# Stick-breaking attention: the last three units of a pair ahead of the next pair's first scores on TensorE, and their weights ahead of its exponents on ScalarE

## The edit

Both loops over pairs are reordered, and nothing else. On TensorE, tail_units of the pair before moves ahead of first_scores of the next pair; values of the pair before stays behind both. On ScalarE, the weights of units 2, 3 and 4 of the pair before move ahead of the exponents of the next pair. VectorE's and GpSimd's lists stay as they are.

```diff
             first_scores(0)
             for pair in range(KC + 1):
+                if pair:
+                    tail_units(pair - 1)
                 if pair + 1 < KC:
                     first_scores(pair + 1)
                 if pair:
-                    tail_units(pair - 1)
                     values(pair - 1)
                 if pair < KC:
                     head_units(pair)
...
             exponentials(0)
             logarithms(0)
             for pair in range(KC + 1):
-                if pair + 1 < KC:
-                    exponentials(pair + 1)
                 if pair:
                     for u in (2, 3, 4):
                         weights(pair - 1, u)
                 if pair + 1 < KC:
+                    exponentials(pair + 1)
                     logarithms(pair + 1)
                 if pair:
```

## What the kernel has to compute

```python
def stick_breaking_core(q, k, v):
    seq = q.shape[2]
    scale = q.shape[-1] ** -0.5
    qf, kf, vf = q.astype(F32), k.astype(F32), v.astype(F32)
    outs = []
    for start in range(0, seq, QBLK):
        end = start + QBLK
        z = jnp.einsum('bhtd,bhsd->bhts', qf[:, :, start:end], kf[:, :, :end]) * scale
        earlier = jnp.arange(end)[None, :] < jnp.arange(start, end)[:, None]
        log_keep = jnp.where(earlier, jax.nn.log_sigmoid(-z), 0.0)
        csum = jnp.cumsum(log_keep, axis=-1)
        log_w = jax.nn.log_sigmoid(z) + (csum[..., -1:] - csum)
        w = jnp.where(earlier, jnp.exp(log_w), 0.0)
        outs.append(jnp.einsum('bhts,bhsd->bhtd', w, vf[:, :, :end]))
    return jnp.concatenate(outs, axis=2).astype(v.dtype)
```

## Baseline

| | |
|---|---|
| time, median of 3 runs | 3067.48 us (3067.04 to 3067.65) |
| the profiled execution | 3069.12 us, span 3067.5 us |
| granted TensorE clock, mean | 0.918 of full speed |
| TensorE busy, whole span | 2670.8 us (87%) |
| stick-breaking stage, in the timeline | about 177 to 347 us from the start |
| 243 to 263 us: TensorE, VectorE, ScalarE, GpSimd busy | 17.80, 10.11, 11.13, 2.32 of 20 us, clock 1.00 |
| ScalarE table load, each (two in a pair) | 1.28 us |
| ScalarE copy of bank 7 to acth, each | 0.58 to 0.60 us |
| ScalarE weights of units 0 and 1 together | 1.06 to 1.09 us |
| TensorE, values of a pair | 2.37 us at 256.50, 4.00 us at 237.41 |

### One profiled run, no edit

One profiled execution on the slowest core, in us unless ns is written; L12 is line 12 of the kernel. 1 busy time (PEld: TensorE's weight loads), 2 busy tenths in 40 slices (PEclk: granted clock), 3 DMA queues, 4 the chain that ended last, 5 costly groups with the idle time before them and its releaser, 6 DMA issues.

```text
span 3067.5 us, 33921 instructions
## 1 busy us (share of the span) xinstructions
PE 2670.8 (87%) x12612; PEld 2105.0 (69%) x12612; DVE 1419.1 (46%) x2045; ACT 1056.3 (34%) x1489; POOL 202.7 (7%) x229
## 2 busy tenths in 40 slices
PE   7979797779989688899997999979797888799998
PEld 5855676568878567674475887768574666588876
DVE  5764388485552544233545333242525544523323
ACT  2245322225551244243433333123323554333311
POOL 1101111010000100000001000010000111100001
PEclk8989998989999889897897999989878999899999
DMA  6720375232222122220011222223210000122222
GB/s 242 267 76 1 113 254 195 83 110 96 99 93 103 62 71 69 69 83 1 1 62 55 96 96 96 90 68 97 71 62 14 16 19 14 43 94 96 96 83 75
DMA packets 178671, 262.88 MB, mean 86 GB/s; under 512 B 8232, under 2 KB 127904, under 8 KB 178592
## 3 DMA queue, kind: packets, MB, share of 16 engines
q1 hardware_dynamic: 156608, 194.00, 19.2%
q0 software_dynamic: 15232, 58.72, 5.4%
q10 hardware_dynamic: 6752, 9.09, 0.9%
HBM read 255.51 MB, written 2.10 MB: 84 GB/s over the span
## 4 chain that ended last, share of the span: by engine, by line
PE 75%; DVE 13%; ACT 6%; issue 4%; POOL 1%; DMA 1%; DVEq 0%; ACTq 0%; SPq 0%; POOLq 0%
PE ps L666 20%; PE ps L667 20%; PE ps L668 19%; PE ps L1136 2%; PE ps L1236 2%; PE ps L1216 2%; PE ps L778 1%; PE ps L820 1%; DVE macc L1873 1%; ACT pnt_h L1748 1%; DVE pnt_l L1860 1%; DVE nst L2365 1%; PE ps L1056 1%; DVE wlo L1856 1%; ACT whi L1361 1%
## 5 line engine op out<-in xcount | busy, mean ns | idle before, releaser
L1856 DVE TENSOR_TENSOR wlo<-raw,whi 128x2048 fp32r<-128x2048 f32 x180 | 412.2, 2290 | 822.8 <-ACT whi L1361 822.5
L666 PE MATMUL ps<-acth,wlo 128*128 128x512 f32 x1696 | 672.2, 396 | 38.6 <-DVE actl L1860 27.0
L667 PE MATMUL ps<-actl,whi 128*128 128x512 f32 x1696 | 669.1, 395 | 0.0
L668 PE MATMUL ps<-acth,whi 128*128 128x512 f32 x1696 | 667.9, 394 | 0.0
L1361 ACT ACTIVATE whi<-raw 128x2048 fp32r<-128x2048 f32 x180 | 343.7, 1910 | 709.3 <-PE ps L668 709.3
L666 PEld LDWEIGHTS ps<-acth,wlo 128*128 128x128 f32 x1696 | 324.6, 191 | 109.8 <-issue 42.0
L668 PEld LDWEIGHTS ps<-acth,whi 128*128 128x128 f32 x1696 | 324.0, 191 | 68.5
L667 PEld LDWEIGHTS ps<-actl,whi 128*128 128x128 f32 x1696 | 324.3, 191 | 67.4
L666 PE MATMUL ps<-whi,hid_l 128*128 128x512 f32 x528 | 209.3, 396 | 9.2 <-issue 9.2
L667 PE MATMUL ps<-wlo,hid_h 128*128 128x512 f32 x528 | 207.4, 393 | 0.0
L668 PE MATMUL ps<-whi,hid_h 128*128 128x512 f32 x528 | 206.9, 392 | 0.0
(11 more groups left out here) (321 smaller groups left out, 3893.7 us busy)
## 6 DMA issues: line engine op xcount, KB each, us to landing
mraw<-in_mod_w POOLq DMA_DIRECT2D x48, 1024.0 KB, 5.5
raw<-in_ffn_w_in SPq DMA_DIRECT2D x44, 1024.0 KB, 5.0
raw<-in_ffn_up SPq DMA_DIRECT2D x22, 1024.0 KB, 5.0
raw<-in_ssm_w_in SPq DMA_DIRECT2D x20, 1024.0 KB, 4.9
raw<-in_ffn_w_out SPq DMA_DIRECT2D x20, 1024.0 KB, 4.9
raw<-in_sb_win SPq DMA_DIRECT2D x12, 1024.0 KB, 4.9
raw<-in_ffn_down SPq DMA_DIRECT2D x10, 1024.0 KB, 4.8
raw<-in_xa_wkv SPq DMA_DIRECT2D x8, 1024.0 KB, 5.0
```

Source lines behind the costliest of these rows:

```text
L666: nc.tensor.matmul(o, ll, rh, start=start, stop=False, skip_group_check=True)
L667: nc.tensor.matmul(o, lh, rl, start=False, stop=False, skip_group_check=True)
L668: return nc.tensor.matmul(o, lh, rh, start=False, stop=stop, skip_group_check=True)
L1856: nc.vector.tensor_tensor(wlo[:, slot, :], raw[:, slot, :], whi[:, slot, :].bitcast(F32), ALU.subtract) \
```

## On the chip

Run time went up by 0.62%.

The changed kernel takes 3088.43 us (median of 4 runs, 3083.25 to 3094.76) against 3067.26 us (3066.32 to 3067.65): the ratio is 1.0062, 95% interval 1.005 to 1.0075. It is slower, by 21 us between the medians, where 8 were forecast, and the runs lie 11.5 us apart where those of before lie 1.3 apart.

What follows compares the result with a forecast made beforehand. The prediction took a ring through all engines, not one engine, to bound the stick-breaking stage. Longer turns cost 11.0 us, less 3.5 at the start, net 7.5, plus half a microsecond for low clock: 3075.5 us, range 3070 to 3081.

Steps and rivals of the forecast that it cites:

- the ring: Stick-breaking stage: the cycle of waits through the engines that sets a turn, forecast to grow from 18.87 to 20.14 us.
- the sum: One turn of the changed loop, first scores through ScalarE's work to the last three units: pieces adding to 20.14 us.
- GpSimd's copy leaves the path: GpSimd's rounding of the next pair's sp, 2.33 us, no longer adds to a turn, as first scores run beside it.
- VectorE's sp_l ends before it matters: VectorE forms sp_l behind the later cap, yet ends before the weights need it; no size given.
- A gain of 3.5 us at the start of the loop: Last units of pair 0 start once its weights are out, ending near 214.45 instead of 217.97 us.
- Half a microsecond for spells of low clock: Added to the net 7.5 us because TensorE's low-clock spells would fall on the path more often.
- ScalarE's own list costs the time: Follow-up rival: ScalarE's reordering alone costs the time, exponents and logarithms done in one piece; 3080 us or more, no chance given.

## Looking back

### Why the time rose, and why the forecast was too low

**Main cause.** The new order has two costs. It makes each turn of the loop over pairs longer at full clock, as TensorE's first scores no longer run while ScalarE works; and it leaves TensorE idle for 2.6 us ahead of the last three units, and in 11 of 12 traced turns these then ran at half clock at first. The second is the larger. With eight otherwise useless products put into that idle stretch the kernel took 3077.58 us against 3092.87 us for the changed kernel and 3070.77 us for the kernel before, all on one chip. So 15.3 of the 22.1 us went when the stretch was filled, 13.5 us of it within the six turns of the traced executions (133.27 against 119.80 us, clock 0.88 against 1.00), and 6.8 us stayed with the longer ring.

**That the ring gets longer, from about 18.9 to 20.1 us a turn, with ScalarE in it: right.** A turn at full clock measured 19.98 us in the changed kernel and 19.97 us on average with the idle stretch filled; in the kernel before, the turns without low clock took 18.61 us. Every piece of the sum (scores 4.05, cap, exponent, load, logarithms, copy, load, weights, last units 6.14 us) stood in the chain at its forecast length to 0.1 us. With the logarithm replaced by a copy, so that both table loads (2 x 1.30 us) went, the turn fell to 18.16 us and the kernel to 3060.96 us, 10 us below the kernel before on that chip; the same edit in the old order changed nothing (ratio 0.9998). The Trainium skill, page "ScalarE: Activation LUTs", section "What ACT_TABLE_LOAD costs", states about 1283 ns for the load, which the traces bear out (1.28 us), and a drain of some 1380 ns beside it, which they do not: the logarithm starts 1.30 us after the load does, and the load 0.02 us after the exponent ends.

**That GpSimd's copy leaves the path and VectorE's sp_l ends before it matters: right.** Neither stands in the chain of a turn. sp_l becomes the limit only once the table loads are gone.

**A gain of 3.5 us at the start of the loop, as the last units of pair 0 no longer wait behind first scores: right but for the clock.** From GpSimd's first rounding to its second the kernel before took 25.02 us, the changed one 23.28 us: 1.7 us gained. What is missing is half clock again. From that rounding to the second cap of pair 1 the changed kernel took 6.79 us against 5.59 us, and for the sums of pair 0 4.94 us against 4.27 us, with 0.50 granted for more of the time. Stretches of the changed kernel, then those at the same places in the kernel before:

```profile
195.00:196.00 1.00, 1.00 (x6) 0.35 (x3) 0.00 (x0) 0.56 (x1) 0.00 (x0) 0.50 0.00 0
206.00:207.00 1.00, 1.00 (x4) 0.88 (x4) 0.41 (x1) 0.78 (x2) 0.00 (x0) 0.50 0.00 0
...
197.00:198.00 1.00, 1.00 (x8) 0.57 (x7) 0.00 (x0) 0.77 (x1) 0.00 (x0) 1.00 0.00 0
207.00:208.00 1.00, 1.00 (x6) 0.66 (x6) 0.41 (x1) 0.99 (x3) 0.00 (x0) 1.00 0.00 0
```

These 1.9 us are not the new order's own. With TensorE's order as before and only ScalarE's list reordered, the same two pieces took 7.30 and 4.84 us, and the stretch 26.83 us.

**Half a microsecond for spells of low clock: the step that failed.** The forecast gave no reason for the size of this term. It took such spells as something that comes now and then and would only lie on the path more often. The half clock cost 10.2 us of the six turns in one trace of the changed kernel and 13.5 us in another. The trace of the kernel before had the sign of it: TensorE already dropped to 0.50 in two turns, in its values (4.00 and 3.93 us instead of 2.37), behind a wait of 0.90 us for the weights (timeline, then a stretch of 1 us):

```profile
237.41 4.00 PE L868 MATMUL ps<-wts,v_s 128*64 128x512 f32 x16 [0.90 <-ACT wts L1467]
256.50 2.37 PE L868 MATMUL ps<-wts,v_s 128*64 128x512 f32 x16 [0.90 <-ACT wts L1467]
275.11 3.93 PE L868 MATMUL ps<-wts,v_s 128*64 128x512 f32 x16 [0.90 <-ACT wts L1467]
...
239.00:240.00 1.00, 1.00 (x6) 0.49 (x4) 1.00 (x1) 1.00 (x2) 0.00 (x0) 0.50 0.00 0
```

And the sum itself said that TensorE would now wait longer once a turn (its own work is 17.9 us of a turn of 20.14). With TensorE kept busy the kernel lay 6.8 and 7.6 us above the kernel before on the same chip, where 8 were forecast. In the first traced execution the stage grew by 18.5 us: 7.5 were forecast without this term, the half clock in the six turns added 10.2 and that at the start 1.9, and the six turns at full clock would have been 1.0 us shorter than forecast in sum. So in that execution the whole miss lies in the low clock. Between the medians the forecast, right in direction, was too small by 13 us; in the executions behind it, which left no trace, the same cause is likely but not shown. The Trainium skill, page "TensorE: Matmul & The Clock Gate", section "HAM oscillation — how this bites in real kernels", describes such a course for a loop whose waits for transfers take about 3 to 5 us: after each wait the array is throttled again and the next burst starts at half rate. The traces show that course at shorter waits, of 2.6 us: 0.50 granted behind the idle time in five of six turns and in six of six, and 1.00 over all six turns when it was filled.

**That ScalarE's own list costs the time: no.** Moving the weights ahead of the exponents on ScalarE alone, with TensorE's order as before, gave a ratio of 0.9995 (0.9985 to 1.0006).

**The spread.** In the first comparison the runs of the changed kernel lie 11.5 us apart. The two traces of the changed kernel differ by 3.2 us in the length of the six turns (130.03 and 133.27 us), and fit the two executions in order (3083.25 and 3088.81 us). That the rest of the spread is this too was argued from these two and not shown; on the other chips the kernel before also spread over 11 and 16 us.

### What to carry to other kernels

When an order is changed in a loop that runs through several engines, sum the new ring from one wait round to the same wait, and then ask how long TensorE stands idle in it: what runs right behind that stretch is to be costed at the half clock also, when it lies on the ring. A stretch that TensorE fills with work off the path has two uses, as overlap and for its clock; eight products whose result nobody reads gave back 15 us here. The order that loses with two table loads in the ring wins by 10 us without them, so where loads can be avoided, that is to be settled before the order is judged. (The copy in the logarithm's place is no way to do it, as the result is another; no kernel here avoids the loads and keeps the logarithm.)

### What was not expected of the hardware

Idle stretches of 2.6 us between long stretches of work were enough for TensorE's granted clock to fall from 1.00 to 0.50, in 11 of 12 turns of two traces. In six of the 11 the fall came in the last 0.8 us of the idle stretch (0.77 in the microsecond from 227, before the products began at 227.88). In the other five it came up to 0.6 us after the products had begun, though the stretch was as long (0.69 in the microsecond from 292, products from 292.02). Those five turns lost 1.6 us each, the six 1.4 us once and 2.8 to 2.9 us otherwise. Two lengths alternate in the second trace: units 2 and 3 take 6.46, 5.11, 6.46, 5.11, 6.43 and 5.10 us where 3.55 is full speed, so half clock costs a turn 2.9 or 1.6 us.

The length of the last wait alone does not decide it. With idle stretches of 0.68 and 1.09 us a turn the clock stayed at 1.00 for 120 us in the filled kernel; in the kernel before, a wait of 0.90 us stood ahead of the values in each of five turns from 218 to 312 us, and the clock fell in two of them. Filling the stretch shortened the wait and raised TensorE's work at once, so the runs do not say which of the two kept the clock up.
